# The 64-token tile of three dense stages, computed in two column halves of the TensorE array

## The diff under test

In the three stages, the matmul of token tile 8 is issued as two. Both have the same 64-column stationary operand. The first streams the first half of the weights' columns and writes PSUM partitions 0 to 63, the second streams the second half of the columns and writes partitions 64 to 127 of the same bank, from column 0. Whatever takes the tile out of PSUM does so in two instructions of half the width. In v1 the row sums of the sample tile get arrays of their own with 32 entries in place of 16.

```diff
@@ -1449,6 +1449,11 @@
                 for hd in range(16):
                     if t in (0, 8) and hd % 4 == 0:
                         pe.wait_ge(s_wo[t // 8][hd // 4], 16)
+                    if i == 8:
+                        for h in range(2):
+                            ins = pe.matmul(out=banks[4 + t % 4][64 * h:64 * h + 64, 0:256], lhsT=mixT[:, hd, 1024:1088],
+                                            rhs=wo(hd, q)[:, 256 * h:256 * h + 256], start=(hd == 0), stop=(hd == 15))
+                        continue
                     ins = pe.matmul(out=banks[4 + t % 4][0:rows, :], lhsT=mixT[:, hd, i * 128:i * 128 + rows], rhs=wo(hd, q),
                                     start=(hd == 0), stop=(hd == 15))
                 ins.then_inc(s_op, 1)
@@ -1510,6 +1515,13 @@
                     dve.wait_ge(s_hx[b], 16 * HP_USE[i])
                 cs = slice(q * 512, (q + 1) * 512)
                 dve.wait_ge(s_op, t + 1)
+                if i == 8:
+                    for h in range(2):
+                        ch = slice(q * 512 + 256 * h, q * 512 + 256 * h + 256)
+                        ins = dve.tensor_tensor(out=hpb[b][0:64, ch], in0=banks[4 + t % 4][64 * h:64 * h + 64, 0:256],
+                                                in1=hpb[b][0:64, ch], op=ALU.add)
+                    ins.then_inc(s_hp, 1)
+                    continue
                 dve.tensor_tensor(out=hpb[b][0:rows, cs], in0=banks[4 + t % 4][0:rows, :], in1=hpb[b][0:rows, cs], op=ALU.add
                                   ).then_inc(s_hp, 1)
             keep(7)
@@ -1527,6 +1539,7 @@
         st2 = rS.take([128, 9, 16], F32)
         s1, s2, rstd1, nmr1 = (rS.take([128, 9], F32) for _ in range(4))
         junk6 = rS.take([128, 256], BF16)
+        st1s, st2s = (rS.take([128, 32], F32) for _ in range(2))
         vsf = view_at(hT_off, [128, 4096], F32)
         gb = view_at(hT_off + 16384, [128, 1024], F32)[0:64, :]
         W16t = view_at(hT_off + 20480, [128, 16, 64], BF16)
@@ -1663,6 +1676,11 @@
                     pe.wait_ge(s_vs, V1_SEQ[t - 6][0] + 1)
             for c in range(16):
                 slab_wait(pe, n, c)
+                if i == 8:
+                    for h in range(2):
+                        ins = pe.matmul(out=bk[64 * h:64 * h + 64, 0:128], lhsT=h1T[:, c, 1024:1088],
+                                        rhs=w[:, c, 128 * h:128 * h + 128], start=(c == 0), stop=(c == 15))
+                    continue
                 ins = pe.matmul(out=bk[0:rows, 0:256], lhsT=h1T[:, c, i * 128:i * 128 + rows], rhs=w[:, c, :],
                                 start=(c == 0), stop=(c == 15))
             ins.then_inc(s_v1, 1)
@@ -1746,6 +1764,19 @@
                 rows = own_rows(i)
                 bk = banks[V1_BANKS[t % 6]]
                 act.wait_ge(s_v1, t + 1)
+                if i == 8:
+                    for h in range(2):
+                        ins = act.activation(out=vb[0:64, 2 * sv + h, 8, :], in_=bk[64 * h:64 * h + 64, 0:128], func=AF.Copy,
+                                             accum_out=st1s[0:64, 2 * sv + h:2 * sv + h + 1])
+                    ins.then_inc(s_va, 1)
+                    act.wait_ge(s_va, 2 * t)
+                    for h in range(2):
+                        ins = act.activation(out=junk6[0:64, 128 * h:128 * h + 128], in_=bk[64 * h:64 * h + 64, 0:128],
+                                             func=AF.Square, accum_out=st2s[0:64, 2 * sv + h:2 * sv + h + 1])
+                    ins.then_inc(s_va, 1)
+                    if k == 14:
+                        rstd_of(7)
+                    continue
                 act.activation(out=vb[0:rows, 2 * sv:2 * sv + 2, i, :], in_=bk[0:rows, 0:256].rearrange("p (a b) -> p a b", a=2),
                                func=AF.Copy, accum_out=st1[0:rows, i, sv:sv + 1]).then_inc(s_va, 1)
                 if t:
@@ -1767,14 +1798,17 @@
                 t = V1_NO[k, 8]
                 sv = 15 - k
                 dve.wait_ge(s_va, 2 * t + 2)
-                dve.tensor_copy(out=vsf[0:64, sv * 256:(sv + 1) * 256], in_=banks[V1_BANKS[t % 6]][0:64, 0:256]).then_inc(s_vs, 1)
+                for h in range(2):
+                    ins = dve.tensor_copy(out=vsf[0:64, sv * 256 + h * 128:sv * 256 + h * 128 + 128],
+                                          in_=banks[V1_BANKS[t % 6]][64 * h:64 * h + 64, 0:128])
+                ins.then_inc(s_vs, 1)
 
             def moments(i):
                 rows = own_rows(i)
                 m, q, n = (a[0:rows, i:i + 1] for a in (s1, s2, nmr1))
                 dve.wait_ge(s_va, 2 * V1_NO[15, i] + 2)
-                dve.reduce_sum(out=m, in_=st1[0:rows, i, :], axis=AX.X).then_inc(s_ln, 1)
-                dve.reduce_sum(out=q, in_=st2[0:rows, i, :], axis=AX.X).then_inc(s_ln, 1)
+                dve.reduce_sum(out=m, in_=st1[:, i, :] if i < 8 else st1s[0:64, :], axis=AX.X).then_inc(s_ln, 1)
+                dve.reduce_sum(out=q, in_=st2[:, i, :] if i < 8 else st2s[0:64, :], axis=AX.X).then_inc(s_ln, 1)
                 dve.wait_ge(s_ln, 5 * i + 1)
                 dve.tensor_scalar(out=m, in0=m, scalar1=1.0 / 4096, scalar2=None, op0=ALU.mult).then_inc(s_ln, 1)
                 dve.wait_ge(s_ln, 5 * i + 3)
@@ -1945,6 +1979,12 @@
                     for c in range(32):
                         if t == 0 and c >= 30:
                             pe.wait_ge(s_gt, c + 1)
+                        if i == 8:
+                            for h in range(2):
+                                ins = pe.matmul(out=banks[OUT1_BANKS[t % 8]][64 * h:64 * h + 64, 0:n // 2],
+                                                lhsT=gT_view(c)[:, 1024:1088], rhs=out1_slab(j)[:, c, h * n // 2:(h + 1) * n // 2],
+                                                start=(c == 0), stop=(c == 31))
+                            continue
                         ins = pe.matmul(out=banks[OUT1_BANKS[t % 8]][0:rows, 0:n], lhsT=gT_view(c)[:, i * 128:i * 128 + rows],
                                         rhs=out1_slab(j)[:, c, :], start=(c == 0), stop=(c == 31))
                     ins.then_inc(s_o7, 1)
@@ -1969,8 +2009,12 @@
                     if i == 0:
                         dve.wait_ge(s_hpF[j], 144)
                     dve.wait_ge(s_o7, t + 1)
-                    dve.tensor_tensor(out=hpF[i][0:rows, c0:c0 + n], in0=banks[OUT1_BANKS[t % 8]][0:rows, 0:n],
-                                      in1=hpF[i][0:rows, c0:c0 + n], op=ALU.add).then_inc(s_a7, 1)
+                    for h in range(2 if i == 8 else 1):
+                        p0, w = (64 * h, n // 2) if i == 8 else (0, n)
+                        ins = dve.tensor_tensor(out=hpF[i][0:rows, c0 + h * w:c0 + h * w + w],
+                                                in0=banks[OUT1_BANKS[t % 8]][p0:p0 + rows, 0:w],
+                                                in1=hpF[i][0:rows, c0 + h * w:c0 + h * w + w], op=ALU.add)
+                    ins.then_inc(s_a7, 1)
                     if j == 4:
                         finish(i)
                         if i == 0:
```

## What the kernel has to compute

```python
# layer 0, behind the two mixers
hp = hp + einsum('bsn,nd->bsd', mix, w_out0)          # 2048 -> 2048
# layer 1
p = einsum('bsd,dn->bsn', rmsnorm(hp, norm1_g), w_in1)
u, v, z = p[..., :4096], layernorm(p[..., 4096:8192], ln_g, ln_b), p[..., 8192:]
hp = hp + einsum('bsn,nd->bsd', u * spatial_mix(v) * silu(z), w_out1)   # 4096 -> 2048
y = rmsnorm(hp, final_g)
```

## The kernel as it stood

| | us |
|---|---|
| median of 3 runs | 2348.56 (2346.19 to 2348.64) |
| profiled execution, its own time | 2347.25 |
| its span, slowest core (core 3) | 2345.7 |
| spans of the 8 cores | 2336.8 to 2345.7 |
| PE busy | 2258.8 (96%) |
| ACT busy | 781.7 (33%) |
| DVE busy | 639.5 (27%) |
| PE share of the chain that ended last | 92% |
| mean granted TensorE clock | 0.989 to 0.993 |

### Its profile

The page is one execution under the profiler, slowest core; times in us unless marked ns, Lnnn a source line. Parts: engine busy times, 40 slices in busy tenths (PEclk is TensorE's granted clock), DMA queues, the critical chain, the costliest instruction groups (busy, mean ns, idle before and its releaser), DMA issues.

```text
span 2345.7 us, 48411 instructions; the slowest of 8 cores (2336.8 to 2345.7 us)
## 1 busy us (share of the span) xinstructions
PE 2258.8 (96%) x17066; PEld 1541.7 (66%) x17066; DVE 639.5 (27%) x1256; ACT 781.7 (33%) x2157; POOL 437.5 (19%) x603
## 2 busy tenths in 40 slices
PE   5799999999999999999889999999999999999998
PEld 4566767667676676767544588886666666655564
DVE  4531111111113444444534300014321122211114
ACT  4425465554654434343522244441000000001111
POOL 1022233323231011100110011134223222210000
PEclk9899999999999999999999999999999999999999
DMA  9844435353354544436794343445543555436353
GB/s 225 210 74 73 75 64 90 69 88 59 65 91 73 94 83 75 81 60 113 120 183 156 120 76 57 73 73 92 88 69 64 96 88 88 73 58 149 75 115 153
DMA packets 104994, 224.54 MB, mean 96 GB/s; under 512 B 16512, under 2 KB 41664, under 8 KB 99008
## 3 DMA queue, kind: packets, MB, share of 16 engines
q0 software_dynamic: 63936, 142.63, 38.0%
q1 hardware_dynamic: 37792, 76.43, 10.2%
q10 hardware_dynamic: 3040, 2.39, 0.4%
HBM read 327.28 MB, written 36.73 MB: 155 GB/s over the span
## 4 chain that ended last, share of the span: by engine, by line
PE 92%; DMA 3%; ACT 2%; issue 2%; DVE 1%; ACTq 0%; POOL 0%; DVEq 0%; POOLq 0%
PE bank L1730 20%; PE bank L745 15%; PE bank L752 14%; PE bank L1666 11%; PE bank L1948 11%; PE bank L1452 5%; DMA o_sv<-arena 2%; PE bank L982 1%; PE bank L1063 1%; PE bank L1220 1%; PE bank L1100 1%; PE bank L1070 1%; DMA arena<-w_in 1%; PE bank L1222 1%; PE bank L1146 1%
## 5 line engine op out<-in xcount | busy, mean ns | idle before, releaser
L1730 PE MATMUL bank<-arena 128*128 128x368 bf16 (+1 forms) x3072 | 477.6, 317 | 0.0
L752 PE MATMUL bank<-arena 128*128 128x256 bf16 (+3 forms) x3328 | 397.0, 277 | 22.9 <-ACT arena L832 16.0
L1730 PEld LDWEIGHTS bank<-arena 128*128 128x128 bf16 x3072 | 297.9, 98 | 169.4 <-issue 0.2
L752 PEld LDWEIGHTS bank<-arena 128*128 128x128 bf16 (+1 forms) x3328 | 328.5, 100 | 79.9 <-issue 30.4
L745 PE MATMUL bank<-arena 128*128 128x368 bf16 (+2 forms) x2048 | 365.4, 332 | 3.1 <-ACT arena L832 1.8
L745 PEld LDWEIGHTS bank<-arena 128*128 128x128 bf16 x2048 | 196.4, 98 | 145.1 <-issue 7.2
L1666 PE MATMUL bank<-arena 128*128 128x256 bf16 (+1 forms) x2304 | 255.2, 273 | 1.5 <-DVE arena L1497 1.5
L1948 PE MATMUL bank<-arena 128*128 128x448 bf16 (+5 forms) x1440 | 250.5, 337 | 0.0
L1666 PEld LDWEIGHTS bank<-arena 128*128 128x128 bf16 (+1 forms) x2304 | 226.1, 99 | 30.3 <-issue 7.0
L1948 PEld LDWEIGHTS bank<-arena 128*128 128x128 bf16 (+1 forms) x1440 | 142.1, 99 | 108.2 <-issue 3.0
L439 POOL DMA_DIRECT2D arena<-w_in x192 | 104.3, 559 | 578.6 <-PE bank L1666 312.0
(11 more groups left out here) (177 smaller groups left out, 2172.4 us busy)
## 6 DMA issues: line engine op xcount, KB each, us to landing
arena<-w_in POOLq DMA_DIRECT2D x320, 256.0 KB, 8.6
arena<-xall SPq DMA_DIRECT2D x24, 1024.0 KB, 10.9
arena<-w_out POOLq DMA_DIRECT2D x12, 896.0 KB, 16.8
arena<-csk POOLq DMA_DIRECT2D x16, 512.0 KB, 5.4
arena<-csv POOLq DMA_DIRECT2D x16, 512.0 KB, 6.2
arena<-cfk POOLq DMA_DIRECT2D x16, 512.0 KB, 5.4
arena<-cfv POOLq DMA_DIRECT2D x16, 512.0 KB, 7.3
arena<-w_out POOLq DMA_DIRECT2D x8, 1024.0 KB, 13.9
```

The source lines that it names most:

```text
L752: ins = pe.matmul(out=bk[0:rows, 0:264 if n == 1 else 256], lhsT=hT[:, c, t0:t0 + rows], rhs=w[:, c, :], start=(c == 0), stop=(c == 15))
L1730: ins = pe.matmul(out=o, lhsT=slab[:, k, wc], rhs=h1T[:, k, t0:t1], start=(k == 0), stop=(k == 15))
```

## Expected

The prediction took TensorE to bound all three stages: 7.0 + 10.2 + 13.6 = 30.8 us saved at best, less 4 for imperfect overlap and 2 for tail and extra instructions, gives 25; 2348.6 - 25 = about 2324 us, range 2316 to 2345.

## Timing with the edit

Run time went down by 1.4%.

| | before | after |
|---|---|---|
| undisturbed runs, us | 2346.19 to 2348.64 | 2313.57, 2313.82 |
| profiled execution, its own time | 2347.25 | 2313.82 |
| its span, slowest core | 2345.7 (core 3) | 2312.2 (core 6) |
| PE busy | 2258.8 | 2213.2 |
| DVE busy | 639.5 | 645.6 |

The ratio after to before is 0.9856, 95% interval 0.9832 to 0.988: about 34 us less. (The plain median of the four runs after, 2425.36 us, contains two in which one die was granted a clock of 0.81 to 0.89; they say nothing of the change.) The prediction was 2324 us, 2316 to 2345.

A forecast was written before the change was run, and what follows sets the result against it.

The forecast's parts named there:

- TensorE is the bound in the three stages: In out0, v1 and the last stage matmuls run back to back, so TensorE time saved comes off the end, except the tail.
- A pair streams for half its columns, in out0 and in the last stage: If both array halves work at once, pairs take 109 ns in out0, 86 in the last stage, saving 7.0 and 13.6 us.
- A v1 pair has a floor near 70 ns: In v1, issuing a load and matmul per half, 35 ns each, limits a pair to near 70 ns; v1 saves 10.2 us.
- Imperfect overlap gives back 4 us: Across the sample tile's pairs, the halves overlap imperfectly, estimated to return 4 us of the 30.8 us best case.
- The tail gives back 2 us: After the last matmul, DVE is still busy with the preceding tile, losing about 1.6 us; extra small instructions cost perhaps 0.4.
- Taking a tile out of PSUM hides behind the next tile: In all three stages, emptying PSUM for one tile is hidden behind the next tile; no separate size given.
- the small extra instructions cost perhaps 0.4 us: The extra small DVE and ACT instructions cost perhaps 0.4 us, counted within the 2 us deducted.
- The halves might not overlap, and doubled loads would then cost 10 ns a pair (2353 us): Strongest opposing case: columns stream as before, doubled loads not fully hidden, 10 ns for each of 480 pairs; slower given 0.09.
- The range: The whole kernel's time was expected between 2316 and 2345 us, around 2324.

## Looking back

### Why the prediction was wrong

The main cause of the gain is that the matmuls to the one half run beside their twins to the other: in v1 the twins start 3.5 ns apart and the pairs 55.7 ns, where a single 256-column matmul took 110 ns. With both matmuls of a pair moved to the same half, and everything else kept, the kernel took 2346.6 us, as the kernel before (ratio 1.0003, 0.9976 to 1.003), against 2313.6 to 2313.8 us with two halves. The prediction had the overlap, as an assumption, and the direction; its time, 2324 us with a lower bound of 2316, was too high by 10 us. Point by point:

- **TensorE is the bound in the three stages.** Right. What the sample tile saved came off the stages whole: out0 went from 133.4 to 126.5 us, v1 from 259.3 to 245.7, the last stage from 250.5 to 236.9, 34.1 us in all.
- **A pair streams for half its columns, in out0 and in the last stage.** Right in size: 7.0 and 13.6 us were forecast, 6.9 and 13.6 measured. That the halves work at once was an assumption, which no row of before shows; after the change a pair of out0 takes 111 ns where one matmul took 218, and with both matmuls in one half the gain is gone.
- **A v1 pair has a floor near 70 ns, because a load and a matmul take at least 35 ns to issue.** This step failed. The 35 ns came from sixteen 16-column matmuls in 0.56 us, a stretch that runs to the end of the last one and so holds its whole 0.17 us; from start to start those matmuls are 25 ns apart. In the changed kernel the pairs of v1 start 55.7 ns apart, as far apart as single 128-column matmuls do in one half (55.9 ns), and the twins of a pair 3.5 ns. v1 gave 13.6 us, not 10.2.
- **Imperfect overlap gives back 4 us.** This step failed, too: no row stands behind the 4 us, and nothing is given back. The change of tile shape at both ends of the sample tile costs about 0.1 us each in v1 (202 or 203 ns from start to start at its front where 109 is usual, and 152 ns at its end where 53 is), but it costs the same before (202 or 203, and 205 where 109 is usual), since the single 64-column matmul had the shape 128*64 already.
- **The tail gives back 2 us.** Right: 1.6 us. TensorE ended at 2301.3 us, and DVE, still scaling tile 7, took up tile 8 at 2302.85.
- **Taking a tile out of PSUM hides behind the next tile, and the small extra instructions cost perhaps 0.4 us.** This holds inside the stages, but not at the end of v1, and it is wrong by 1.9 us there. The first spatial mix waits until GpSimd has normalised the last tiles, and GpSimd waits until ACT has taken out the last sample tile. Before, GpSimd was ready 0.2 us ahead of TensorE; after, TensorE waited 1.7 us. ACT needs 1.51 us for a sample tile in four passes over two partition halves, where it needed 0.82 us in two passes, and two such tiles stand last. With the matmuls of one half queued ahead of the other's, a v1 tile was only 0.19 us shorter than with no overlap, but ACT's passes were the same, and 1.2 us of the 1.7 were there; so most of the wait is the price of the split passes, as far as these traces tell; no run took the tile out in unsplit passes. With GpSimd's two last instructions made 0.59 us shorter the wait fell from 1.69 to 1.11 us.
- **The halves might not overlap, and doubled loads would then cost 10 ns a pair (2353 us).** The condition did not come. The price was tried with both matmuls in one half: the three stages were together 1.1 us longer than before, not 4.8, so the doubled 110-ns loads are nearly all hidden.
- **The range.** The terms measured add to 34.1 - 1.9 - 1.6 = 30.6 us, which from the median of 2347.6 us would give 2317. The last 3 us lie in the attention stages, where nothing was changed: the slowest core reached out0 at 1199.3 us in the first trace of before and at 1196.7 in the trace of the changed kernel. Over all executions without a lowered clock on any core, ten of the kernel before reached out0 at 1193.9 us in the mean and eleven of the changed kernel and its variants at 1192.2 (standard error of the difference 0.5 us). So 1 to 2 us of the 3 come with the changed program, by a way that no run shows, and the rest is no more than the scatter from one execution to the next. A range whose lower end was one sum with deductions had no room for either.

The distance of 10 us between forecast and result is made up of 4 us for the overlap that gave nothing back, 3.4 for the floor in v1, 3.3 in front of out0, 1.0 because the forecast started from 2348.6 us and all four runs of before have the median 2347.6, and 0.4 in the tail, less 1.9 for the wait behind v1 and 0.1 in out0.

### What to carry to other kernels

A token tile with 64 rows as the stationary operand took as long for each matmul here as one with 128 rows: 109 or 110 ns from start to start for 256 columns in v1 before. Splitting its moving columns in two, each half written to its own 64 PSUM partitions, halved its time on TensorE (7.11 us for the 64 pairs of out0, 13.93 before). It took matmuls that alternate between the halves: with all of one half first, 0.19 us of the 0.89 us of a v1 tile were left of the gain. Before such a gain is booked in full, look at each place where the faster engine meets another one with little slack, and at what the change adds to that other engine's work: here two meeting points took back 3.5 of 34.1 us. And measure an issue floor from start to start within a run of equal instructions, not from a short stretch over its count, since the stretch holds the whole duration of its last instruction.

### What the runs showed of the hardware that was not expected

- Matmuls that write the second half started before the last ones of the first half, which are issued ahead of them. With the 16 of one half of a v1 tile all issued first, the second half's first one started 50 ns before the 14th of the first half, and the two trains overlapped for 3 to 4 starts. The records do not name the half of each matmul; that the train beginning at 1408.415 us is the second one is read from its spacing and from the 243 ns of its first record, the duration that in the changed kernel only the first matmul of each half has in 14 of 16 v1 tiles (all others have 216 to 220). No run shows how TensorE comes to this order.
- ACT's passes over 64x128 values of PSUM, each followed by the read of its row sum, start 0.25 to 0.27 us apart when both halves of the tile lie in partitions 0 to 63, and 0.37 to 0.39 us apart when one lies in partitions 0 to 63 and the other in 64 to 127: 1.12 against 1.51 us for the four passes over a tile.
- A GpSimd multiply-add over a third fewer elements (1024 in place of 1536 per partition) took 2.00 us instead of 2.29 while DVE worked on its own, larger share beside it (1.08 us in the median for 3072 elements per partition instead of 0.95 for 2560), so moving elements from one to the other bought little here. No run shows how much of that is GpSimd's own.
- v1, uz and the last stage repeat to 0.1 us from core to core and from run to run (two cores, in two different traces, were 1.7 us longer in v1), while the attention stages in front spread over 8 to 12 us between the cores of one execution, with the granted clock of these cores at 0.988 to 0.993 over the whole run.
